# Reordered ScalarE and VectorE queues, an end by rows, and two more weight sums by accumulating transfers in a two-layer hybrid encoder

## The edit

In quads 2 and 3 the sum 11+12+22 is made by the same kind of transfer as 11+12, in two halves. The multiplications `weigh_21` go from VectorE to ScalarE. The end of the last layer is done by rows of 128 features: the last half of the last product is signalled after its first row, each row is added and squared alone, and TensorE adds the three pieces of the sum of squares as it sums over the partitions; all rows are then finished by VectorE, where GpSimd finished the last two before. The second part of the first x is loaded behind two pieces of the weight. The rest of the diff is order: calls of the same helpers change places in the lists of ScalarE and VectorE.

```diff
-BY_DMA = [(0, SUM_1112), (1, SUM_1112), (2, SUM_1112), (3, SUM_1112)]
+BY_DMA = [(0, SUM_1112), (1, SUM_1112), (2, SUM_1112), (2, SUM_111222), (3, SUM_1112), (3, SUM_111222)]
...
 # SyncE
-            for dh in range(2):
-                load_x(sp, 0, dh)
+            load_x(sp, 0, 0)
             for k in range(PIECES):
+                if k == 2:
+                    load_x(sp, 0, 1)
                 sp.dma_start(w_raw[:, 0, k], for_w_in[0, W_IN_ORDER[0], 0, :, k]).then_inc(first_in[k], 16)
...
 # TensorE, down_half and the end
+                        if (layer, b, i, h, n) == (DEPTH - 1, NBLK - 1, SUM_ALL, 1, 0):
+                            mm.then_inc(row_done, 1)
...
-            sum_rows("end", DEPTH, 1)
+            pe.wait_ge(acc_step.sem, acc_step.at(squares_at("end", DEPTH), ADDS + 3))
+            pe.wait_ge(sums_turned, norm_of("end", DEPTH, 0) + 1)
+            for n in range(3):
+                if n:
+                    pe.wait_ge(row_squared, n)
+                mm = pe.matmul(sum_of(0), ones[:], acc[:, 1, 0] if n == 0 else squares_of["end"][:, 1, n - 1],
+                               start=(n == 0), stop=(n == 2))
+            mm.then_inc(sums_ready, 1)
...
 # ScalarE
+                def weigh_21(h):
+                    act.wait_ge(x_added.sem, x_added.at(layer, x_adds_to(OUT, SUM_ALL, h)))
+                    for k in (2 * h, 2 * h + 1):
+                        ins = nc.scalar.activation(t21[:, k], x[:, k, HALF:], ACT.Copy,
+                                                   scale=norm_weights[:, 2 * layer + 1, k:k + 1])
+                    ins.then_inc(rows_21.sem, 1)
...
-            for n in (6, 7):
-                square_rows("end", DEPTH, n)
-            act.wait_ge(y_last, 1)
+            square_rows("end", DEPTH, 6)
+            act.wait_ge(acc_step.sem, acc_step.at(squares_at("end", DEPTH), ADDS + 1))
+            for n in range(2):
+                act.wait_ge(row_added, n + 1)
+                nc.scalar.activation(squares_of["end"][:, 1, n], x[:, 2 + n, HALF:], ACT.Square, scale=MEAN
+                                     ).then_inc(row_squared, 1)
+            act.wait_ge(y_ready, 2 * ROW_PAIRS)
             act.dma_start(y_turned[:, 6:8, HALF:], x[:, 6:8, HALF:]).then_inc(y_out, 16)
...
 # GpSimd
                 def add_half(quad, i, h):
-                    assert i == SUM_1112
-                    pool.wait_ge(*low_made(layer, quad * PRODUCTS + B11, h))
+                    before, name = {SUM_1112: (B11, "12"), SUM_111222: (SUM_1112, "22")}[i]
+                    pool.wait_ge(*low_made(layer, quad * PRODUCTS + before, h))
...
                 for quad in range(2, QUADS):
+                    if quad < 4:
+                        add_half(quad, SUM_111222, 0)
+                        add_half(quad, SUM_111222, 1)
                     add_last_to_12(quad)
...
-            nc.gpsimd.tensor_tensor(xx, xx, mean_root[:, HALF:].unsqueeze(1).to_broadcast([P, 2, HALF]), ALU.mult
-                                    ).then_inc(y_last, 1)
...
 # VectorE, up(b): first up quad, and the order of the differences
                     if b == 0:
                         first_difference()
                         weight_half(item + 1, 1)
+                        next_difference()
                         weight_half(item + 2, 0)
-                        next_difference()
-                        weight_sum(q, SUM_111222, 0)
+                        third_difference()
                         weight_half(item + 2, 1)
                         in_diff_lo_of(0)
                         hidden_sum(b, B21, 0)
+                        add_squares("n2", layer, 7)
                         hidden_sum(b, B21, 1)
-                        add_squares("n2", layer, 7)
+                        mean_rows(norm_of("n2", layer, 1), HALF, sum_of(1))
+                        last_difference()
                         weight_half(item + 3, 0)
                         in_diff_lo_of(1)
-                        mean_rows(norm_of("n2", layer, 1), HALF, sum_of(1))
-                        third_difference()
-                        weight_sum(q, SUM_111222, 1)
-                        last_difference()
                         weight_half(item + 3, 1)
...
 # VectorE, down(b)
+                    weight_half(item + 2, 0)
                     add_to_x(layer, b, B11, 0)
-                    weight_half(item + 2, 0)
+                    if b != OUT:
+                        weight_sum(q, SUM_111222, 0)
                     add_to_x(layer, b, B11, 1)
-                    weight_sum(q, SUM_111222, 0)
...
 # VectorE, the end
             finish_rows(0, 0)
             add_squares("end", DEPTH, 6)
+            dve.wait_ge(acc_step.sem, acc_step.at(squares_at("end", DEPTH), ADDS + 2))
+            nc.vector.tensor_tensor(acc[:, 1, 0], acc[:, 1, 0], acc[:, 1, 1], ALU.add).then_inc(acc_step.sem, 1)
+            for n in range(2):
+                if n == 0:
+                    dve.wait_ge(row_done, 1)
+                else:
+                    dve.wait_ge(step_done.sem, step_done.at(DEPTH - 1, STEP["down", NBLK - 1, SUM_ALL, 1] + 1))
+                row = x[:, 2 + n, HALF:]
+                nc.vector.tensor_tensor(row, row, down_chain[1][:, n, 0:HALF], ALU.add).then_inc(row_added, 1)
             finish_rows(0, 1)
-            add_to_x(DEPTH - 1, NBLK - 1, SUM_ALL, 1)
             finish_rows(0, 2)
-            add_squares("end", DEPTH, 7)
+            mean_rows(norm_of("end", DEPTH, 1), HALF, sum_of(0))
             finish_rows(0, 3)
-            mean_rows(norm_of("end", DEPTH, 1), HALF, sum_of(1))
             spread_root("end", DEPTH, 1)
-            for two in range(ROW_PAIRS - 1):
+            for two in range(ROW_PAIRS):
                 finish_rows(1, two)
```

More of the change, by code:

```diff
@@ L1334, in up @@
                     if b == 0:
+                        weigh_21(1)
+                        weight_half(item + 1, 1)
                         copy_product(b, B11, 0)
-                        weight_half(item + 1, 1)
                         weight_half(item + 2, 0)
+                        square_rows("n2", layer, 7)
                         in_diff_hi_of(0)
@@ L1344, in up @@
                         weight_half(item + 3, 0)
-                        in_diff_hi_of(1)
-                        square_rows("n2", layer, 7)
-                        in_diff_hi_of(2)
                     if b != 0:
                         weight_half(item + 1, 1)
-                        copy_product(b, B11, 1)
+                    if b == 0:
+                        in_diff_hi_of(1)
+                    if b != 0:
                         weight_half(item + 2, 0)
                         weight_half(item + 2, 1)
+                        copy_product(b, B11, 1)
                         weight_half(item + 3, 0)
                     weight_half(item + 3, 1)
+                    if b == 0:
+                        in_diff_hi_of(2)
+                        in_diff_hi_of(3)
+                        direct_hi_of(2)
                     weight_half(item + 4, 0)
                     copy_product(b, SUM_1112, 0)
+                    weight_half(item + 4, 1)
+                    weight_half(item + 5, 0)
                     copy_product(b, SUM_1112, 1)
-                    if b == 0:
-                        in_diff_hi_of(3)
                     square_hidden(b, B21)
-                    if b == 0:
-                        direct_hi_of(2)
+                    weight_half(item + 5, 1)
                     a_item_hi(b, B11)
-                    weight_half(item + 4, 1)
                     copy_product(b, SUM_111222, 0)
-                    weight_half(item + 5, 0)
-                    weight_half(item + 5, 1)
+                    weight_half(item + 6, 0)
                     copy_product(b, SUM_111222, 1)
-                    weight_half(item + 6, 0)
                     weight_half(item + 6, 1)
@@ L1389, in down @@
                     weight_half(item + 3, 0)
+                    a_item_hi(b, SUM_111222)
                     weight_half(item + 3, 1)
+                    if b == OUT:
+                        direct_hi_of(0)
                     if squared:
                         square_rows(*norm, 0)
-                    a_item_hi(b, SUM_111222)
+                    weight_half(item + 4, 0)
                     if turns:
@@ L1423, in down @@
                     if squared:
+                        square_rows(*norm, 4)
+                    if b < NBLK - 1:
+                        weight_half(item + 7, 0)
+                        weight_half(item + 7, 1)
+                    if squared:
                         square_rows(*norm, 5)
                     if b < NBLK - 1:
-                        weight_half(item + 7, 1)
+                        weight_half(item + 8, 0)
                     if b == OUT:
+                        weigh_21(0)
                         square_rows(*norm, 6)
-                    if b < NBLK - 1:
-                        weight_half(item + 8, 0)
```

(140 more changed lines are left out.)

126 lines of the change are left out of this document (51 added, 75 removed).

## The computation

```python
def hybrid_layer(x, ...):
    n = rms_norm(x, ln1_w)
    q, k, v, g, gate_b, gate_c, hc = jnp.split(n @ w_in, SPLITS, axis=-1)
    ...                                   # rotary q and k, chunked retention, group norm, swish gate
    u = gate_c * hc                       # short causal convolution of width 3, times gate_b
    ...
    x = x + jnp.concatenate([ret_out, conv_out], axis=-1) @ w_out
    h2 = rms_norm(x, ln2_w)
    return x + jnp.square(jax.nn.relu(h2 @ w_up)) @ w_down
# D_MODEL = 1024, D_FF = 4096; then y = rms_norm(x, ln_f_w)
```

## Baseline

| | us |
|---|---|
| median of 3 runs (lowest, highest) | 1353.99 (1353.22, 1356.76) |
| profiled execution: its own time | 1355.63 |
| its span in the profile | 1353.8 |
| TensorE busy in the span | 1322.9 (98%) |
| VectorE busy | 1107.1 (82%) |
| ScalarE busy | 636.2 (47%) |
| GpSimd busy | 187.1 (14%) |
| HBM over the span | 132 GB/s |

### Its profile

How to read it: one execution, slowest core, us unless ns; L and a number is a source line. 1 busy time by engine, 2 the same in 40 slices (tenths; PEclk the granted TensorE clock), 3 DMA queues, 4 the chain that set the end, 5 groups by cost and what they waited for, 6 DMA issues and landing times.

```text
span 1353.8 us, 21415 instructions
## 1 busy us (share of the span) xinstructions
PE 1322.9 (98%) x8790; PEld 1283.5 (95%) x8790; DVE 1107.1 (82%) x1305; ACT 636.2 (47%) x754; POOL 187.1 (14%) x161
## 2 busy tenths in 40 slices
PE   8999999989999999999999999999899999999995
PEld 6789999989999999999988899999899999999995
DVE  6747889999968868868975687999997697796797
ACT  6215445546435445444623264555553554544552
POOL 1623011020000000000044220012100000000002
PEclk9999999989999999999999999999999999999998
DMA  8372766555545445455145556765645545545432
GB/s 261 114 230 54 174 125 164 119 124 137 144 104 147 129 116 158 126 113 167 32 156 135 162 101 147 181 114 136 138 114 134 145 110 138 142 110 154 126 63 78
DMA packets 117914, 180.22 MB, mean 133 GB/s; under 512 B 4853, under 2 KB 43893, under 8 KB 117817
## 3 DMA queue, kind: packets, MB, share of 16 engines
q1 hardware_dynamic: 85576, 123.91, 28.5%
q0 software_dynamic: 31680, 54.53, 24.3%
q10 hardware_dynamic: 560, 0.41, 0.1%
HBM read 171.42 MB, written 7.41 MB: 132 GB/s over the span
## 4 chain that ended last, share of the span: by engine, by line
PE 78%; DVE 15%; issue 4%; POOL 1%; DMA 1%; ACT 1%; SPq 0%; DVEq 0%; POOLq 0%; ACTq 0%
PE pair L931 34%; PE pair L1014 29%; PE pair L769 11%; DVE ring L1942 4%; DVE x L1913 1%; DVE a_ring L2120 1%; PE pair L811 1%; POOL root_of L1561 1%; DVE raws L1952 1%; DVE acc L1737 1%; DMA raws<-in_w_in 1%; PE pair L831 1%; DVE s_raw L2155 0%; DVE t L1969 0%; DVE t L2093 0%
## 5 line engine op out<-in xcount | busy, mean ns | idle before, releaser
L1014 PE MATMUL pair<-a_ring,ring 128*128 128x320 f32 x3360 | 496.6, 309 | 2.5 <-DVE a_ring L2112 2.5
L1014 PEld LDWEIGHTS pair<-a_ring,ring 128*128 128x128 f32 x3360 | 493.5, 188 | 3.7 <-DVE a_ring L2112 3.0
L1197 ACT ACTIVATE ring<-raws 128x1024 fp32r<-128x1024 f32 x304 | 317.0, 1056 | 304.6 <-PE pair L1014 147.3
L1942 DVE TENSOR_TENSOR ring<-raws,ring 128x1024 fp32r<-128x1024 f32 x304 | 366.8, 1218 | 61.2 <-ACT ring L1197 61.0
L931 PE MATMUL pair<-mlp_in_hi,ring 128*128 128x320 f32 x1792 | 400.7, 311 | 7.2 <-DVE hidden L1972 7.1
L931 PEld LDWEIGHTS pair<-mlp_in_hi,ring 128*128 128x128 f32 x1792 | 302.9, 189 | 8.5 <-DVE hidden L1972 7.6
L931 PE MATMUL pair<-mlp_in_lo,ring 128*128 128x320 f32 x896 | 278.3, 311 | 0.0
L931 PEld LDWEIGHTS pair<-mlp_in_lo,ring 128*128 128x128 f32 x896 | 169.7, 189 | 0.3 <-issue 0.2
L1913 DVE TENSOR_TENSOR x<-x,pair 128x640 f32<-128x640 f32 x140 | 112.8, 815 | 26.8 <-PE pair L1014 26.1
L931 PE MATMUL pair<-ch_in_hi,ring 128*128 128x320 f32 x512 | 113.0, 308 | 1.5 <-DVE c L1972 1.5
L769 PE MATMUL pair<-pair_a,norm_hi 128*128 128x512 f32 x320 | 101.9, 400 | 3.0 <-DVE pair_a L1714 1.7
(11 more groups left out here) (185 smaller groups left out, 1444.0 us busy)
## 6 DMA issues: line engine op xcount, KB each, us to landing
raws<-in_w_mlp_up SPq DMA_DIRECT2D x32, 1024.0 KB, 5.5
raws<-in_w_mlp_down SPq DMA_DIRECT2D x32, 1024.0 KB, 5.2
raws<-in_w_in SPq DMA_DIRECT2D x16, 1024.0 KB, 5.7
raws<-in_w_mlp_up POOLq DMA_DIRECT2D x16, 1024.0 KB, 8.6
raws<-in_w_mlp_down POOLq DMA_DIRECT2D x16, 1024.0 KB, 9.0
w_raw<-in_w_in SPq DMA_DIRECT2D x10, 1024.0 KB, 7.0
past_state<-in_state_ret SPq DMA_DIRECT2D x16, 512.0 KB, 7.0
raws<-in_w_in POOLq DMA_DIRECT2D x8, 1024.0 KB, 9.0
```

Of the source, the lines that this page charges most:

```text
L1014: mm = pe.matmul(out[:, n, 0:HALF], item_half(item, h, a)[:, k, n * P:(n + 1) * P], a_item[:, c, k], start=(i in (B11, B21, SUM_1112) and ...
L1197: nc.scalar.activation(item_half(item, h, 0), raw_half(quad, RAW_OF[i], h), ACT.Copy).then_inc(half_hi.sem, 1)
L1942: nc.vector.tensor_tensor(item_half(item, h, 1), raw_half(quad, RAW_OF[i], h), f(item_half(item, h, 0)), ALU.subtract).then_inc(half_lo.se ...
```

## A guess before measuring

The prediction took TensorE to set the time nearly everywhere, with gains only where it stands still or runs at a lower clock, and after its last product. Sum: 1354 - 12 - 2 = 1340 us, between 1332 and 1349.

## Measured

Slower: a run takes 0.73% more time than it did.

The changed kernel takes 1365.85 us (median of 4 runs, 1364.68 to 1367.0) against 1355.07 us for the kernel before in the same runs: a ratio of 1.0073, 95% interval 1.0051 to 1.0094. It is slower by 0.7%, where 1340 us had been forecast. The profiled execution took 1367.0 us, its span is 1365.2 us; before the span was 1353.8 us, so 11.4 us are to be found.

The account below looks back on a forecast made before the run.

Parts of the forecast that it names:

- TensorE's idle time in the output and first up quads: Output product and first up product: 10 us idle plus some 5 us of lower clock, about 12 of 15 us won back.
- the four stretches summed: Four 25 us stretches, taken as two per layer, with TensorE idle for 1.5 + 1.3 + 3.5 + 3.7 = 10 us.
- TensorE waits for VectorE's order, not for data from memory: Same stretches: VectorE busy up to 25.00 of 25 us; taking four sums of 1.22 us per layer from it relieves 4.9 us.
- The strongest way to the other side: Eight new half transfers each land 3 us too late: 24 us lost against 14 won, about 1364 us; slower given 0.05.
- The reordering wins: Putting what TensorE needs next first helps in the stretches; steady blocks have no gap, so nothing won and little lost there.
- The end gains 2 us: After the last product, 4.5 us of adding, squaring and summing shrink by about 2 us when done by rows.

Follow-up runs that it names:

- two other executions with the old order: The kernel before with the sums 11+12+22 of quads 2 and 3 made by transfers (1371.0 us), and the kernel before with twice the descriptor memory (1348.09 us).

## Looking back

### Why the prediction was wrong

The kernel was forecast at 1340 us and took 1365.9, where the kernel before took 1355.1. The main cause: GpSimd's accumulating transfers run one at a time in this kernel, and the change puts four more of them per layer into the output and first up quads (the output product and the first up product, each made of seven small products of two halves), where they already followed each other. A new half transfer lands after 5.9 us, the next starts 0.3 us later, and so the last transfer of the output quad of layer 0 started at 250.55 us, where it started at 241.19 us once transfers could overlap. With the sums put back on VectorE and the rest of the change kept, the kernel took 1353.4 us, 12.4 us less; with twice the memory for the transfers' descriptors (4 KB in each partition instead of 2 KB) and one array moved to make room for it, so that transfers overlap, it took 1335.7 us, 30.1 us less. The kernel before gains 6 us by the same edit (1348.1 us), so not all of the 30 us is the price of the change.

- *TensorE's idle time in the output and first up quads, 10 us and some 5 us of lower clock, can be won, and about 12 of the 15 us come back.* The size was about right, though the rows were misread. Of the four stretches summed, three lie in layer 0 and one in layer 1, and not two in each; the first (175 to 200 us) lies ahead of the output product, which starts at 224.25 us, and two other executions with the old order have no idle time there; a stretch of layer 1 (875 to 900 us, TensorE busy for 23.82) was left out. Counted by half products, the two quads took 107.9 us together in layer 0 and 106.9 us in layer 1 before, where 28 halves at the steady 3.52 us are 98.6, so 17.7 us were there. With twice the memory TensorE is without a gap at 225 to 275 us, its clock is 1.00 in every stretch from 225 to 325 us and from 925 to 975 us, and the two quads together are 6.6 us (layer 0) and 5.6 us (layer 1) shorter than before, 12.2 us, of which the memory alone gives 4.9 in the old order. In the kernel as changed they were not shorter but longer.
- *TensorE waits for VectorE's order, not for data from memory, so four sums per layer taken from VectorE win time.* This is the step that failed. It counted what the transfers take from VectorE (1.22 us a sum) and put at nothing what they do to the queue they enter. VectorE was relieved, and then stood idle behind ScalarE, which stood idle behind a transfer (9.20 us in the longest case): the output and first up quads together got 8.9 us (layer 0) and 9.8 us (layer 1) longer instead of shorter. The trace of before showed it already: GpSimd sat 4.8 us with no wait shown ("issue") between two transfers, each time until the one ahead had landed.
- *The strongest way to the other side: eight half transfers, each 3 us too late, 24 us lost, 1364 us.* The total was close (1365.9) and slower was given a chance of 0.05, but the closeness is partly luck: the two quads lost 18.7 us in both layers together and not 24, and 7.5 us were won elsewhere and not 14. It went by the landing time of a transfer of 1 MB (9.0 us), while the new halves are 512 KB (5.9 us). The mechanism was half right. The product of the new sum itself started without a gap in both quads; late were the products behind it, through the orders of ScalarE and VectorE that waited for a half, and through the old transfers that queued behind the new ones. Cut to a quarter of their bytes, in the same order and with the same waits (three quarters of those sums left out), the transfers left the output quad without loss and the kernel took 1344.1 us.
- *The reordering wins, and little can be lost in the steady blocks.* The steady blocks kept their 3.52 us; the win held only in part. With the sums put back on VectorE the new order was 4.8 us ahead of the kernel before at the first output quad (executions with the old order differ there by up to 2.7 us), gave 2.2 and 2.4 us back in the first up quads, and had 0.4 us left at the last product (1353.4 us). With twice the memory, too, the new order with VectorE's sums is at 1347.6 us, as the old order is at 1348.1 us. Only together with the transfers and the memory does it come to 1335.7 us.
- *The end gains 2 us.* It gained 2.7 us (19.13 to 16.45 us from the start of the last half product to the end), with two pairs of finished rows ahead of the mean (1.85 us), as the forecast had it.

The time between two starts was set by the memory for descriptors: for the same pair of transfers it was 6.23 us with 2 KB and 0.75 us with 4 KB. The Trainium skill, page "DMA: Bandwidth & Descriptors", section "SWDGE vs HWDGE vs iDMA", says that a GpSimd core computes the descriptors of such transfers and appends them to rings in a carveout of SBUF. The runs agree with that as far as the size of this memory counts; how many descriptors a transfer needs, no run here shows. The accumulating transfers of 512 KB took 5.9 us. The Trainium skill, page "DMA: Bandwidth & Descriptors", section "Anatomy of one DMA — SWDGE (gpsimd) path", gives about 2.0 us plus the bytes over 436 GB/s for a transfer. An estimate by it for 512 KB is 3.2 us; the measurement decides.

What stays open: with twice the memory, the changed kernel is 11.9 us faster than the same kernel with its sums on VectorE (1335.7 against 1347.6 us). The new transfers with twice the memory in the old order were not run, and VectorE's sums were tried in one place of the new order only, so how the 11.9 us divide between the transfers and an order made for them is not known. GpSimd's own list was not reordered either: the last transfer of each quad stands there behind a whole block that is needed for an earlier product.

### What to carry to other kernels

Before work is handed to a queue because an engine is full, read how that queue starts its transfers: idle time of the issuing engine with no semaphore behind it, ending as the transfer ahead lands, meant here that transfers ran one at a time, and then each new transfer costs its landing time to all that wait behind it. Count the queue as an engine with a busy time of its own in the stretch concerned. If its starts are bound by memory for descriptors, a little memory found elsewhere may be worth more than an order: here 2 KB more in each partition brought 30.1 us.

### What the runs showed of the hardware

- Accumulating transfers from HBM of 512 KB in the output quad took 5.9 us one at a time and 6.0 us with others in flight (medians). One of 1 MB took 8.5 us with nothing beside it, 11.3 us in flight with a half, and 12.06 us beside a load of SyncE.
- With 2 KB per partition for GpSimd's descriptors the next transfer starts 0.3 us after one of 512 KB or 1 MB has landed, so that the starts lie 6.2 us (behind 512 KB) to 8.8 us (behind 1 MB) apart; with 4 KB they lie down to 0.75 us apart. A transfer of 128 KB, a quarter of the rows, was followed by the next after 1.2 us even with 2 KB.
- The 4 KB alone, with one array moved, made the kernel before 0.5% faster (ratio 0.9951).
